# A long convolution on a folded signal and folded taps, in an eight-core mixer kernel

## The chip, the cores and the metric

The kernel runs on the 8 cores of one Trainium2 chip, all with the same program and each with its own order of the 256 tokens. The metric is device microseconds of the slowest core. Before the change three runs took 583.66, 604.47 and 581.82 us (median 583.66). The engines are TensorE (PE in the profile, its weight loads PEld), VectorE (DVE), ScalarE (ACT), GpSimd (POOL) and SyncE (SP, which here only issues transfers). A "record" is one line of TensorE's trace; a float32 matmul leaves two records.

## The reference

A first block mixes 256 tokens of width 1024, half by a two-sided mLSTM of four heads, half by a Hyena operator, and an MLP follows; a second block does attention, pooling and a mixture of retrieved experts. The change is in the Hyena half:

```python
def two_sided_fft_conv(u, k_fwd, k_bwd, bias):
    kern = jnp.concatenate([k_fwd, jnp.zeros_like(k_fwd[:1]), k_bwd[:0:-1]], axis=0)
    K = jnp.fft.rfft(kern, axis=0)
    U = jnp.fft.rfft(u, n=2 * S, axis=1)
    y = jnp.fft.irfft(U * K[None], n=2 * S, axis=1)[:, :S]
    return y + u * bias

filt = hyena_filters(S, ...)              # two sides, two orders, from a small sine network
z = cv[..., HV]                           # after a width-3 convolution
z = cv[..., HX1] * two_sided_fft_conv(z, filt[:, 0, 0], filt[:, 1, 0], fb[0])
z = cv[..., HX2] * two_sided_fft_conv(z, filt[:, 0, 1], filt[:, 1, 1], fb[1])
y_h = group_rms(z, 8, hyena_norm_w)
```

S is 256 and there are 512 channels. The transforms are products with cosine and sine matrices.

## The kernel before, in words

**The order.** Each engine's program is written out by hand, and semaphores join them; each engine works strictly in its own order. The first stage runs 28 steps `s` (`N_MIX`), each with one weight tile of 512 KB: `conv_tile` (24 matmuls of 256 columns, L508 to L510) or `value_tile`. A weight tile reaches TensorE through three engines: ScalarE rounds it in two halves (`round_half`, L1144), VectorE subtracts for the rest (`rest_half`, L1522; two tiles, `BY_GPSIMD`, are left to GpSimd, L2123), and only then may TensorE use it; there are two such pairs of buffers. ScalarE and VectorE handle tile s+1 at the top of step s. After a conv tile VectorE scales the sums (`conv_scale`, L1563), ScalarE adds the middle tap (L1175) and VectorE the two outer ones (`conv_sides`, L1552 and L1554, in the next step). Beside it VectorE accumulates streamed modulation tiles (`add_ada`, L1697 and L1700).

**The filters.** A sine network of three layers runs at steps 2 to 8 (`filter_layer` on TensorE, `fold_start` and `fold_end`, L1566 to L1583, on VectorE, `filter_sine`, L1180, on ScalarE). At steps 9 to 14 `make_taps` (L618) makes eight blocks of taps of 128 x 512, one per order, side and half of the lags, from 64 rows; `window_taps` (L1588) weights them. At steps 16 and 17 `mix_kernels` (L1593, L1594) makes sum and difference of the two sides, 1024 elements wide each.

**The transforms.** A spectrum has 256 frequencies, in two blocks `f` of 128. `forward` (L633) makes one block of the signal's spectrum: cosine and sine, each over both halves of the tokens, 4 matmuls of 128x512, or 8 records, of float32. It runs at steps 16 and 19 for the first convolution and at steps 23 and 24 for the second. `spectrum(o, n)` (L653) makes the five parts of the kernel's spectrum of order `o`, 2 matmuls each: n = 0 to 4 are spread over steps 17 to 21, and ScalarE copies each out of PSUM (L1190). `multiply_spectra` (L1626 to L1629) is the complex product, with its two additions on GpSimd (L2151, L2153). `inverse(t)` (L659) gives one half of the tokens from 4 matmuls (8 records). Both halves run at step 22; for the second convolution half 0 runs at step 26 and half 1 at step 27.

**The heads.** Each of four mLSTM heads goes `head_scores` (PE), `head_masks` (DVE, L1644), `head_exps` (ACT, L1201), `head_weights` (DVE, L1653), `head_products` (PE, L676 to L681), `head_divide` (DVE, L1665 to L1686, which ends by raising `hm_ready`). Heads 0 to 3 fall in steps 21 to 27.

**The end of the stage.** After the last step come `head_divide(3)`, `conv_sides(19)`, the transposes of the second gate (PE, L817), their copies (ACT, L1305), the heads' norm (ACT squares L1208 and root L1302, DVE L1803), then `turn_mixed(hm)` (PE, L823), `multiply_z2` (DVE, L1795), the group norm, `turn_mixed(z)`, and the eight output tiles. The transfers of tiles are planned by `plan_fetches`: each slot is refilled when its tile was used, in one order on SP's queue.

Two pieces of ScalarE's program matter below, steps 26 and 27 and the head of every step:

```python
for s in range(N_MIX):
    if s >= 3: round_tile(mix_at(s + 1))
    if s and mix_tile(s - 1)[0] == "conv": conv_middle(mix_tile(s - 1)[1])
    ...
    if s == 26: head_exps(2)
    if s == 27:
        head_exps(3)
        for h in range(3): square_head(h)
```

## Time and profile before

| | |
|---|---|
| profiled execution | 581.19 us |
| its span (slowest of 8 cores; 575.7 to 579.9) | 579.9 us |
| PE matmul busy | 521.2 us, 90% |
| DVE busy | 397.5 us, 69% |
| ACT busy | 287.4 us, 50% |
| POOL busy | 103.9 us, 18% |
| chain that ended last | PE 65%, DMA 16%, DVE 12%, ACT 4% |
| L633 (forward), L653 (spectra), L659 (inverses): records | 32, 40, 32 |
| mean granted TensorE clock, by core | 0.902 to 0.909 |

Busy time is summed per engine, so a share says how full an engine is and not what the span waits for. The chain is followed back from the last instruction through what released each step. The stage that the change touches ends at about 192 us of the span; the MLP and the second block fill the rest. The 1.3 us between the profiled execution's time and its span lie outside the instructions.

### The profile page before, as it was taken

The page shows a single profiled execution, that of the slowest core. Times are in us where ns is not written, and L with a number is a line of the kernel's source. Part 1 is how long each engine was busy: PE and PEld are TensorE (multiplying, and loading weights), DVE is VectorE, ACT ScalarE, POOL GpSimd, SP SyncE. Part 2 cuts the span into 40 slices and gives each one's busy share as a digit, 9 for nine tenths or more (in the row PEclk, how much of TensorE's full clock was granted, in tenths as well). Part 3 has the DMA queues.
Part 4 walks back from the last instruction along what each step waited for, and adds up shares of the span by engine and source line. Part 5 has one row for each costly group of instructions (what it writes and reads, how often), then busy time and mean ns, then how long its engine had stood idle before and what let it go on. Part 6 is the DMA issues. An engine that isn't in the chain of part 4 may idle for free.

```text
span 579.9 us, 9033 instructions; the slowest of 8 cores (575.7 to 579.9 us)
## 1 busy us (share of the span) xinstructions
PE 521.2 (90%) x3393; PEld 395.1 (68%) x3393; DVE 397.5 (69%) x743; ACT 287.4 (50%) x672; POOL 103.9 (18%) x115
## 2 busy tenths in 40 slices
PE   3999999999997999999999999999999777777773
PEld 3876766566775988999999999988777653222221
DVE  2888887577897757997887888468861585434433
ACT  4748333472455548999996555545452122111112
POOL 1000000120311211443340011012300052233300
PEclk9999999999999999999999999999999966555555
DMA  8878736456310597999899899761999659999993
GB/s 242 247 231 290 250 117 209 140 153 222 133 46 31 150 323 232 314 298 317 264 294 320 270 308 309 236 205 49 289 335 317 180 186 329 338 348 336 348 335 108
DMA packets 33627, 139.87 MB, mean 241 GB/s; under 512 B 3877, under 2 KB 4144, under 8 KB 29296
## 3 DMA queue, kind: packets, MB, share of 16 engines
q1 hardware_dynamic: 27648, 100.68, 53.5%
q0 software_dynamic: 5648, 38.26, 19.8%
q8 instruction: 27, 0.44, 0.3%
q10 hardware_dynamic: 288, 0.36, 0.3%
q14 instruction: 16, 0.13, 0.1%
HBM read 139.15 MB, written 0.13 MB: 240 GB/s over the span
## 4 chain that ended last, share of the span: by engine, by line
PE 65%; DMA 16%; DVE 12%; ACT 4%; issue 3%; SPq 0%; DVEq 0%; ACTq 0%
PE psum L552 19%; DMA experts<-in_experts,expert_i 14%; PE psum L551 9%; PE psum L508 6%; PE psum L510 6%; PE psum L509 6%; PE psum L653 3%; DMA mixT<-in_x 2%; PE psum L633 2%; PE psum L1113 1%; PE psum L618 1%; PE psum L1011 1%; PE psum L1002 1%; PE psum L659 1%; PE psum L823 1%
## 5 line engine op out<-in xcount | busy, mean ns | idle before, releaser
L1522 DVE TENSOR_TENSOR w_lo<-ring,w_hi 128x512 fp32r<-128x512 f32 x104 | 70.2, 714 | 22.4 <-ACT w_hi L1144 22.0
L552 PE MATMUL psum<-ff,w_hi 128*128 128x448 f32 x256 | 80.8, 374 | 0.0
L552 PE MATMUL psum<-h,w_hi 128*128 128x448 f32 x256 | 79.8, 375 | 0.0
L508 PE MATMUL psum<-h,w_hi 128*128 128x256 f32 (+1 forms) x256 | 76.5, 299 | 1.4 <-DVE w_lo L1522 0.6
L2027 DVE CUSTOM_DVE_ANT_0 experts<-experts,psum 128x1024 f32<-128x1024 f32 x32 | 39.0, 1221 | 53.5 <-DMA experts<-in_experts,expert_i 50.7
L509 PE MATMUL psum<-h,w_hi 128*128 128x256 f32 (+1 forms) x256 | 71.5, 279 | 0.0
L510 PE MATMUL psum<-h,w_lo 128*128 128x256 f32 (+1 forms) x256 | 71.5, 279 | 0.0
L1144 ACT CAST w_hi<-ring 128x512 fp32r<-128x512 f32 x106 | 61.1, 618 | 14.1 <-PE psum L510 8.6
L551 PE MATMUL psum<-ff,w_lo 128*128 128x224 f32 x248 | 66.5, 268 | 0.0
L551 PE MATMUL psum<-h,w_lo 128*128 128x224 f32 x224 | 60.2, 269 | 0.1
L1113 PE MATMUL psum<-experts,weigh 128*32 128x256 f32 x256 | 34.1, 626 | 26.1 <-ACT weigh L1500 25.7
L1522 DVE TENSOR_TENSOR w_lo<-ahead,w_hi 128x512 fp32r<-128x512 f32 x70 | 47.3, 711 | 14.5 <-ACT w_hi L1144 13.1
L508 PEld LDWEIGHTS psum<-h,w_hi 128*128 128x128 f32 x256 | 49.0, 191 | 9.8 <-issue 6.1
L2183 POOL DMA_INDIRECT experts<-in_experts,expert_i x32 | 30.1, 941 | 112.9 <-DVE expert_i L2067 55.7
L552 PEld LDWEIGHTS psum<-ff,w_hi 128*128 128x128 f32 x256 | 47.7, 188 | 3.7 <-issue 0.2
L509 PEld LDWEIGHTS psum<-h,w_hi 128*128 128x128 f32 x256 | 49.0, 191 | 1.2 <-issue 1.2
L510 PEld LDWEIGHTS psum<-h,w_lo 128*128 128x128 f32 x256 | 49.0, 191 | 0.0
L551 PEld LDWEIGHTS psum<-ff,w_lo 128*128 128x128 f32 x248 | 47.3, 191 | 1.3 <-issue 0.4
L552 PEld LDWEIGHTS psum<-h,w_hi 128*128 128x128 f32 x256 | 45.9, 189 | 3.4 <-issue 0.4
L1498 ACT ACTIVATE gelus<-dots 128x1 f32<-128x1 f32 x32 | 6.5, 203 | 81.2 <-DVE dots L2027 81.2
L1144 ACT CAST w_hi<-ahead 128x512 fp32r<-128x512 f32 x72 | 41.7, 621 | 6.2 <-PE psum L552 5.3
L551 PEld LDWEIGHTS psum<-h,w_lo 128*128 128x128 f32 x224 | 42.7, 191 | 0.9 <-DVE h L1863 0.4
(373 smaller groups left out, 991.9 us busy)
## 6 DMA issues: line engine op xcount, KB each, us to landing
ring<-in_tiles SPq DMA_DIRECT2D x71, 512.0 KB, 6.3
ahead<-in_tiles SPq DMA_DIRECT2D x68, 512.0 KB, 6.5
more_ring<-in_tiles SPq DMA_DIRECT2D x49, 512.0 KB, 6.1
const<-in_const POOLq DMA_DIRECT2D x1, 1504.0 KB, 10.0
mixT<-in_x SPq DMA_DIRECT2D x2, 512.0 KB, 9.5
const<-in_const POOLq DMA_DIRECT2D x2, 512.0 KB, 7.8
xT<-in_x_kept SPq DMA_DIRECT2D x1, 896.0 KB, 9.1
ks<-in_filt_w POOLq DMA_DIRECT2D x1, 512.0 KB, 7.1
```

What stands on the lines that cost most here:

```text
L508: mm(out, weight[0], moving[0], start=start, stop=False, skip_group_check=skip)
L509: mm(out, weight[0], moving[1], start=False, stop=False, skip_group_check=skip)
L510: return mm(out, weight[1], moving[0], start=False, stop=stop, skip_group_check=skip)
L551: mm(banks[bank][:, KEPT_COLS], w[1], both[:, 0, :], start=False, stop=False)
L552: step = mm(banks[bank][:, 0:2 * KEPT], w[0], both, start=begin, stop=last and c == DC - 1)
L633: step = mm(banks[(6, 7, 3, 4)[b]][:, :], mat[:, t, chunk(f)], z[:, t, :], start=t == 0, stop=t == TT - 1)
L653: step = mm(banks[(2, 5)[i % 2]][:, :], matrix(t), src[:, o, t, :], start=t == 0, stop=t == TT - 1)
L1113: step = mm(banks[4][quarter_rows(q), 0:QUARTER], weigh[:, i, :], experts[i % BUFFERS][:, 1, quarter(q)], start=i == 0, stop=i == STAGES * ...
L1144: nc.scalar.copy(w_hi[:, turn(j) % 2, half(n)], tile_of(j)[:, half(n)]).then_inc(tile_rounded, 1)
L1522: tt(w_lo[:, turn(j) % 2, half(n)], tile_of(j)[:, half(n)], w_hi[:, turn(j) % 2, half(n)], ALU.subtract).then_inc(rest_by_vector, 1)
L2027: nc.vector.tensor_tensor_reduce(in_rows, in_rows, psum[:, HALF * spread_bank(i):HALF * (spread_bank(i) + 2)], 1.0, 0.0, ALU.mult, ALU.add ...
L2183: nc.gpsimd.indirect_dma_start(experts[b][:, :, :].rearrange("p a n -> p (a n)"), None, experts_d, bass.IndirectOffsetOnAxis(expert_i[:, s ...
```

## The change

The signal and the taps are folded about the middle of the 256 positions before they are transformed: z(t) + z(255-t) and z(t) - z(255-t), for 128 values of t. Even and odd frequencies, now the two blocks, then need 128 rows each in place of 256.

- `forward(f)`: 2 matmuls in place of 4, four times. `spectrum`: n = 2 and n = 4 take 1 matmul in place of 2, for both orders. The first inverse keeps its 8 matmuls, both at step 22; the second (`inverse_in_parts`) makes an even and an odd part with 4 matmuls, all at step 26, and nothing is left at step 27.
- New on VectorE: `fold_z` at step 7, two operations of 512 elements; `fold_taps`, two of 512 per order, in place of `mix_kernels`, two of 1024 per order; `fold_z1`, two of 512 after the first inverse; sum and difference of the two parts of the second inverse after `conv_sides(19)`, two of 512. The second gate is read from PSUM, so ScalarE's two copies of it go.
- New on ScalarE: a signed copy of the hidden layer behind the third sine, and TensorE's first taps wait for it; reversed copies of the first gate (step 13) and of the second gate (before and between the last squares); a copy of the odd part (`q_part`) at the end of step 26, behind a wait for the second inverse.
- The last sine layer has 128 rows in place of 64, so that the taps come from 128 rows.
- On GpSimd: the bias is added to the taps by two one-row additions in place of two transfers; the third transfer of constants (1600 KB in place of 1504 KB) is issued after the third sine in place of the first; its rest of output tile 1 waits for `hm_ready` 4.
- Two slots of the stream are opened at steps 5 and 15 in place of 18, and other PSUM banks are used at the end. TensorE waits for `z2_ready` after the first `turn_mixed`, and for all four heads before it.

The diff, cut to its core:

```diff
-               PLACE["mix", 18]: [(slot, "kernels_mixed") for slot in AHEAD_OF[0:2]],
+               PLACE["mix", 5]: [(AHEAD_OF[1], None)],
+               PLACE["mix", 15]: [(AHEAD_OF[0], "taps_made")],
...
-        def forward(z, f):
-            for b, mat in ((2 * f, fwd_cos), (2 * f + 1, fwd_sin)):
-                for t in range(TT):
-                    step = mm(banks[(6, 7, 3, 4)[b]][:, :], mat[:, t, chunk(f)], z[:, t, :], start=t == 0, stop=t == TT - 1)
-            step.then_inc(forward_done, 1)
+        def forward(f):
+            mm(banks[(6, 3)[f]][:, :], z_cos[:, f, :], zx[:, 0, f, :], start=True, stop=True)
+            mm(banks[(7, 4)[f]][:, :], z_sin[:, f, :], zx[:, 0, 1 - f, :], start=True, stop=True).then_inc(forward_done, 1)
...
+            if n in (2, 4):
+                nc.tensor.wait_ge(folded, taps_folded[o])
+                matrix, src = (kernel_even_sin, taps_minus[o]) if n == 2 else (kernel_odd_sin, kd[:, o, 1, :])
+                mm(bank, matrix, src, start=True, stop=True).then_inc(spec_summed, 1)
+            else:
+                matrix = {0: kernel_even, 1: kernel_last, 3: kernel_odd}[n]
+                for t in range(TT):
+                    step = mm(bank, matrix[:, t, :], ks[:, o, t, :], start=t == 0, stop=t == TT - 1)
+                step.then_inc(spec_summed, 1)
...
+        def inverse_in_parts():
+            for b, (first_part, second_part) in enumerate((((inv_cos, yr, 0), (inv_sin, yi, 1)), ((inv_sin, yi, 0), (inv_cos, yr, 1)))):
+                for n, (mat, y, f) in enumerate((first_part, second_part)):
+                    step = mm(banks[6 + b][:, :], mat[:, f, :], y[:, f, :], start=n == 0, stop=n == 1)
+                step.then_inc(back_done, 1)
...
             if s == 26:
                 ...
                 nc.tensor.wait_ge(spec_multiplied, 2 * TT)
-                inverse(0)
+                inverse_in_parts()
                 head_products(2)
             if s == 27:
                 head_products(3)
-                inverse(1)
...
             act(hid[rows_of, :], hid[rows_of, :], ACT.Sin).then_inc(filt_sin, 1)
+            if n == 2:
+                nc.scalar.wait_ge(filt_sin, 3)
+                act(hid_signed[:, 1:T], hid[:, 1:T], ACT.Identity, scale=sign).then_inc(hid_ready, 1)
...
             if s == 26:
                 head_exps(2)
+            if s == 26:
+                nc.scalar.wait_ge(back_done, 2 * TT)
+                nc.scalar.copy(q_part, banks[7][:, :]).then_inc(z_copied, 1)
             if s == 27:
                 head_exps(3)
...
         round_tile(mix_at(N_MIX + 1))
+        reverse_gate2(0, 3)
         load_table(ACT.Sqrt)
+        reverse_gate2(3, 1)
         square_head(3)
...
-        def mix_kernels(o):
-            ...
+        def fold_taps(o):
+            nc.vector.wait_ge(taps_windowed, 4 * o + 4)
+            tt(taps_minus[o], kd[:, o, 0, :], kd[:, o, 1, :], ALU.subtract).then_inc(folded, 1)
+            nc.vector.wait_ge(folded, taps_folded[o] - 1)
+            tt(kd[:, o, 1, :], kd[:, o, 0, :], kd[:, o, 1, :], ALU.add).then_inc(folded, 1)
+
+        def fold_z():
+            nc.vector.wait_ge(conv_left, HC)
+            for dst, op in ((z_plus, ALU.add), (z_minus, ALU.subtract)):
+                step = tt(dst, cv[:, 0:HC, 0:P], cv[:, 0:HC, T - 1:P - 1:-1], op)
+            step.then_inc(folded, 1)
...
+        def fold_z1():
+            ...
+            tt(zx[:, 0, 0, :], prod[:, 0, :], prod[:, 1, :], ALU.add)
+            tt(zx[:, 0, 1, :], prod[:, 0, :], prod[:, 1, :], ALU.subtract).then_inc(folded, 2)
...
         conv_sides(19)
+        nc.vector.wait_ge(z_copied, 5)
+        for t, op in enumerate((ALU.add, ALU.subtract)):
+            tt(zx[:, 1, t, :], banks[6][:, :], q_part, op).then_inc(vector_chain, 1)
+            y_parts = chain()
...
+        nc.gpsimd.wait_ge(filt_sin, 3)
+        nc.gpsimd.memset(hid[FILTER_HIDDEN:P, 0:1], 0.0).then_inc(hid_ready, 1)
         nc.gpsimd.wait_ge(filt_sin, 1)
         nc.gpsimd.wait_ge(taps_loaded, 32)
         nc.gpsimd.dma_start(c1[:, windows:N_CONST1], const1_d[:, windows:N_CONST1]).then_inc(taps_loaded, 16)
...
+        nc.gpsimd.wait_ge(hm_ready, M_HEADS)
         rest_tile(BY_GPSIMD[1])
```

## Rows read from the trace of the kernel before

**Rows 1.** Stretches: from:to, length, busy us of PE, PEld, DVE, ACT, POOL; clock, DMA.

```profile
130.00:151.00 21.00, 21.00 (x103) 13.95 (x102) 15.19 (x36) 6.33 (x14) 0.00 (x0) 1.00 0.62 203
151.00:178.00 27.00, 25.84 (x132) 17.46 (x130) 26.18 (x68) 16.35 (x44) 10.25 (x8) 1.00 0.24 79
```

**Rows 2.** Chain that ended last, in order of time: start, us, what.

```profile
84.52 3.43 PE psum L633 x8
129.93 6.87 PE psum L659 x16
```

**Rows 3.** Timeline, s = 8 to 10: start, us, instruction, count, idle before.

```profile
46.71 1.29 DVE L1522 TENSOR_TENSOR w_lo<-ring,w_hi 128x512 fp32r<-128x512 f32 x2 [0.59 <-ACT w_hi L1144]
52.67 1.29 DVE L1522 TENSOR_TENSOR w_lo<-ring,w_hi 128x512 fp32r<-128x512 f32 x2 [0.99 <-ACT w_hi L1144]
51.71 0.42 ACT L1180 ACTIVATE hid<-hid 64x256 f32<-64x256 f32 x1 [0.77 <-DVE hid L1583]
52.18 1.12 PE L618 MATMUL psum<-ks,hid 64*128 64x512 f32 x2 [0.79 <-ACT hid L1180]
```

**Rows 4.** Timeline, s = 19: sigmoid, copy, second forward transform.

```profile
105.62 1.26 ACT L1273 ACTIVATE og<-psum,rstd_col 128x512 f32<-128x512 f32 x2
106.78 0.58 ACT L1190 COPY spec_i<-psum 128x512 f32<-128x512 f32 x1
106.94 3.70 PE L633 MATMUL psum<-scratch,const 128*128 128x512 f32 x8 [1.16 <-ACT og L1273]
```

**Rows 5.** Timeline, s = 22 to 24: first inverse, heads, convolution tile.

```profile
136.83 0.69 DVE L1633 TENSOR_TENSOR scratch<-psum,scratch 128x512 f32<-128x512 f32 x1 [2.74 <-PE psum L659]
145.40 0.28 DVE L1654 SCALAR_TENSOR_TENSOR wts<-psum,wts 128x128 f32<-128x128 f32 x1
150.80 0.42 DVE L1563 TENSOR_TENSOR square<-psum,rstd 128x256 f32<-128x256 f32 x1 [1.57 <-PE psum L510]
146.39 0.39 PE L676 MATMUL psum<-v_sb,wts 128*128 128x129 f32 x2
```

**Rows 6.** Timeline, s = 26 to 27: second inverse and ScalarE beside it.

```profile
164.54 3.70 PE L659 MATMUL psum<-cv,const 128*128 128x512 f32 x8
164.75 1.13 ACT L1144 CAST w_hi<-ahead 128x512 fp32r<-128x512 f32 x2
...
167.92 0.69 ACT L1201 ACTIVATE wts<-wts,ccol 128x128 f32<-128x128 f32 x2 [1.54 <-DVE wts L1644]
170.28 0.22 DVE L1665 SCALAR_TENSOR_TENSOR dens<-psum,guard 128x2 f32<-128x2 f32 x2
```

**Rows 7.** Timeline: VectorE beside GpSimd, twice.

```profile
157.91 1.26 POOL L2153 TENSOR_TENSOR cv<-cv,mixT 128x512 f32<-128x512 f32 x1
...
174.52 2.50 POOL L2123 TENSOR_TENSOR w_lo<-ahead,w_hi 128x512 fp32r<-128x512 f32 x2 [10.75 <-ACT w_hi L1144]
158.05 1.41 DVE L1552 SCALAR_TENSOR_TENSOR cv<-square,cols,cv 128x255 f32<-128x255 f32 x1
...
175.89 1.40 DVE L1686 TENSOR_TENSOR mixT<-mixT,og 128x256 f32<-128x256 f32 x1
```

**Rows 8.** Timeline after the last head.

```profile
177.22 0.47 DVE L1552 SCALAR_TENSOR_TENSOR cv<-square,cols,cv 128x255 f32<-128x255 f32 x1
180.13 3.27 PE L823 MATMUL psum<-const,mixT 128*128 128x224 f32 x16 [0.77 <-DVE mixT L1803]
```

**Rows 9.** First matmuls, and stretches around a later idle TensorE.

```profile
8.56 3.70 PE L578 MATMUL psum<-mixT 128*128 128x256 f32 x8 [8.56 <-DMA mixT<-in_x]
462.00:466.00 4.00, 0.00 (x0) 0.00 (x0) 3.69 (x12) 0.22 (x1) 0.00 (x0) 1.00 0.02 4
469.00:476.00 7.00, 6.98 (x32) 5.90 (x33) 5.31 (x24) 0.76 (x3) 4.70 (x5) 0.50 0.91 284
476.00:480.00 4.00, 3.97 (x36) 3.24 (x34) 3.76 (x12) 1.23 (x2) 0.94 (x1) 0.97 0.97 293
```

**Rows 10.** DMA issues of the page.

```profile
const<-in_const POOLq DMA_DIRECT2D x1, 1504.0 KB, 10.0
```

More of the change, by code:

```diff
@@ L616, in make_taps @@
                 nc.tensor.wait_ge(taps_windowed, n)
[L617 to L619 removed]
+            mm(banks[5][:, :], (hid, hid_signed)[d][:, chunk(t)], f4[:, half(order)], start=True, stop=True).then_inc(taps_made, 1)
         def turn_z(n):
[L622 removed]
+            nc.tensor.wait_ge(*((reversed_copy, 1) if n else (folded, z_folded)))
             for t in range(TT):
@@ L1302, in scalar_program @@
         act(head_sums[:, :, :], head_sums[:, :, :], ACT.Sqrt, bias=eps_col, scale=1.0 / P).then_inc(head_root, 1)
-        for t in range(TT):
-            nc.scalar.wait_ge(gate2_turned, t + 1)
-            nc.scalar.copy(gate2[:, t, :], banks[t][:, :]).then_inc(gate2_copied, 1)
         def round_mixed(c, bank, gain_of):
@@ new lines, in constants @@
+    alt = (-1.0) ** lanes
+    even, odd = 2 * lanes, 2 * lanes + 1
+    z_cos = np.concatenate([np.cos(angle(odd, even)), np.cos(angle(odd, odd))])
+    z_sin = -np.concatenate([np.sin(angle(odd, even)), np.sin(angle(odd, odd))])
+    inv_cos, inv_sin = (2 * np.concatenate([a[:P].T, a[P:].T]) / (2 * T) for a in (z_cos, z_sin))
+    inv_cos[0] = 1.0 / (2 * T)
+    inv_sin[0] = -alt / (2 * T)
+    inv_back = -np.concatenate([inv_sin[:P], inv_cos[P:]])
+    z_sin[:P, 0] = -alt
+    taps = np.cos(angle(2 * tap_of, even))
@@ L2258, in constants @@
+    last = taps.copy()
+    last[:, 0] = (-1.0) ** tap_of
+    odd_taps = np.cos(angle(2 * tap_of, odd))
+    even_sin, odd_sin = -np.sin(angle(2 * lanes, even)), -np.sin(angle(2 * lanes, odd))
+    odd_sin[0] = -np.sin(angle(np.array([2 * P]), odd))[0]
     tri_mask = np.concatenate([np.where(lanes[:, None] <= lanes, 0, NEG), np.where(lanes[:, None] >= lanes, 0, NEG)], axis=1)
     const1 = pack(CONST1, N_CONST1, {
-        "emb": emb, "window": by_tile(window), "fwd_cos": by_tile(cos), "fwd_sin": by_tile(sin_nyq),
```

220 lines of the change are left out of this document (117 added, 103 removed).

## The prediction

> **What bounds the kernel now.** I read the stretches first, to see which engine is full where; then the chain, for the price of a transform; then the timelines of the four engines side by side, at each place where the change puts or takes something. From 130 to 151 us TensorE is busy 21.00 of 21.00 us and VectorE 15.19; from 151 to 178 VectorE is busy 26.18 of 27.00 [rows 1]. So the stage changes hands: until s = 24 TensorE's order sets the pace, and behind it VectorE's. The seam shows in one row: at 150.80 VectorE has waited 1.57 us for TensorE's sums [rows 5], and it does not wait that long again before 178. Work taken from TensorE ahead of the seam can move the end; work taken behind it can't.
>
> **What goes from TensorE.** 8 records of a forward transform hold the chain for 3.43 us, 16 of the first inverse for 6.87 [rows 2], so a record costs 0.43. Gone are 16 records of forward, 8 of the spectra and 8 of the second inverse: 32 x 0.43 = 13.7 us of busy time. By place: forward at s = 16 1.71; one matmul each at s = 18, 19, 20 and 21, 3.43; forward at s = 19 1.71; at s = 23 and 24 1.71 each; the inverse at s = 27 3.43. The last two, 5.1 us, lie behind the seam and count nothing.
>
> **What comes ahead of it.** Two 512-wide operations of VectorE with both inputs in SBUF take 1.29 us as a pair [rows 3]. `fold_z` at s = 7 costs such a pair, less the 0.59 that VectorE idled before the next rest at 46.71: about 0.6 of delay, which runs through the third layer to the sine at 51.71. Behind the sine the signed copy and its own wait hold ScalarE another 0.45 (0.32 to 0.42 for the sine of the same width, and a semaphore). TensorE stood idle 0.79 for that sine, and the next rest idled 0.99 for ScalarE's rounding [rows 3]. So all passes: +1.05 us. Rows 64 to 128 cost nothing: lanes run side by side. `fold_taps` is half of `mix_kernels`, and VectorE has room there, so 0; the bias rows, the reversed copy of the first gate and the early slots: 0, behind VectorE's and ScalarE's idle time. The third transfer of constants took 10.0 us [rows 10]; issued at 53 it lands near 64, and it is first read at 84. That one I cost at nothing; without the cover of the five ring slots it would be a late tile, bounded by one landing less than the slack, 0 to 3 us.
>
> **How much arrives.** At s = 19 TensorE waits 1.16 us for the sigmoids [rows 4], which wait for the sum made right after that step's tile. Ahead of that sum lie forward at s = 16 and one matmul: 2.57 - 1.05 = 1.5 us early. The matmul between sum and sigmoid wins only idle time. Then forward 1.71 and two matmuls 1.71: the first inverse starts 4.9 us early. VectorE multiplies its second half (136.83, released by TensorE) and now folds, +1.3: it runs 3.6 us early through modulation, masks, tile rest and head weights, and ends the weights of head 1 at 145.4 + 0.2 - 3.6 = 142.0. `head_products(1)`, at 146.39 before, waits for these: 4.4 us early. Of forward at s = 23 thus hardly anything arrives. Tile 24 follows, and the seam with it: **-4.4 us**.
>
> **What comes behind the seam.** (a) The copy of the odd part. ScalarE comes to it at 164.75, in the old times, and waits for the second inverse, 164.54 + 3.70 = 168.24. Its start is set by VectorE's spectral products, so a faster TensorE does not advance it. The copy takes 0.48 to the next start [rows 4], and only then comes the rounding of the first output tile, which began at 164.75: now 168.7, 3.95 late. Behind it stand the middle tap and `head_exps(3)`, which had 1.54 us of idle before them [rows 6]: 2.4 late, at 170.3. VectorE waits for them twice, with the tile's rest and with the last head's weights; `head_divide(2)` moves from 170.28 to 172.65. **+2.4**. (b) GpSimd's rest of output tile 1 went beside `head_divide(3)`, and L1686 took 1.40 us where 256 elements else take 0.4: that 1.0 comes back. Now GpSimd begins when that operation ends, beside `conv_sides(19)`. L1552 took 1.41 beside GpSimd and 0.47 alone [rows 7, 8]; the first outer tap goes ahead, the second meets the first half of the 2.50 us: +1.1 (0 to 1.25). Net +0.1. (c) VectorE's sum and difference, 1.25 us, come ahead of the heads' norm; beside them ScalarE's last squares and root now stand behind the reversed copy of the last block, 1.3 us in all. The two overlap; less the 0.2 between the norm's last operation and TensorE's start at 180.13, **+1.0**. The gate's two copies go, but TensorE then waits for the norm alone.
>
> The Trainium skill, SBUF — State Buffer, section "Who interferes with whom", says that VectorE with two SBUF inputs and GpSimd reading SBUF exclude each other for a whole instruction. The 1.41 against 0.47 agrees. By that rule the second outer tap waits a full half, 1.25 us, and sum and difference, which have one input in PSUM, wait for nothing; the sum would be 0.15 us higher.
>
> (d) The clock. TensorE ends its last head product at 172.65 + 1.4 = 174.05 and then has nothing, the inverse of s = 27 being gone, until `conv_sides(19)` ends near 180.7: 6.6 us. In the one such stretch of the trace it did nothing from 462 to 466, and afterwards the granted clock was 0.50, that is 1.2 in place of 2.4 GHz, with 6.98 of 7.00 us busy, before it came back (0.97) [rows 9]. At the start 8 records of 256 columns take 3.70 us, half speed, and the clock is up after that [rows 9]. `turn_mixed(hm)`, 3.27 us at full clock [rows 8], would run at half for 3.7 to 7 us: +1.9 to +3.3, or 0 if the clock doesn't fall. I take **+2.4**, between the two rows.
>
> **The sum.** -4.4 + 2.4 + 0.1 + 1.0 + 2.4 = +1.5 us, on the profiled execution's own 581.19: 582.7. That execution lies 2.5 below the median of the three runs, which a run of 604 lifts; the other two are 581.82 and 583.66, so 582.7 is also about what a quiet median would show. All of this is small: two per cent, about what a measurement of this kernel can tell from no change, is 11.7 us, and the seam lets through at most 8.6 of the 13.7.
>
> **Rivals.** (1) The clock holds. The four transposes of the gate and the late start decide it; for it, the clock stayed 1.00 through the shorter gaps from 130 to 178 [rows 1]. Then -0.9: 580.3. Chance 0.2. (2) The second inverse doesn't hold ScalarE. TensorE might reach it earlier if the spectral products were earlier; against it, VectorE is full there, 26.18 of 27 [rows 1]. Without (a) there is no long idle and no (d): -4.4 + 1.1 = -3.3, and -6 if VectorE follows TensorE more closely at s = 23: 575 to 578. Chance 0.19. (3) Transfers: the later 1.6 MB meet the ring's loads of steps 12 to 15. A tile late by 1 to 3 us, ahead of the seam, all of it arrives: 584 to 586. Chance 0.07. (4) Slower than the bound: the clock, once down after the idle, stays down through the output tiles. These are eight tiles of 24 matmuls on TensorE, from 184 to 213 us; at half clock each us busy costs one more. It decides from about 12 us of low clock; price 12 to 20 us: 595 to 602. For it, 7 us full of work did not bring it back; against it, the next 4 had 0.97 [rows 9]. Chance 0.03. (5) The change doesn't take the records away: the matrices are half as tall in the diff, so 0.01. My forecast, 581.5 to 585, has 0.5.
>
> The range reaches from 576.5, inside rival 2, to 586.5, which takes in rival 3, the upper bound of (d) and a quiet run as high as 583.66 before. Faster by over 2% would need 570, more than the seam lets through: 0.01. Slower by over 2%: rival 4 and what I haven't seen, 0.04. Within: 0.95.
>
> **What would show it.** PE records of forward 16, of the spectra 32, of the inverses 24; PE busy near 507 plus the low clock's share. The first taps start about 1 us later than 52.18. The first inverse starts near 124.9, VectorE's L1563 of step 24 near 146.4, its wait for TensorE under 1.2 us. ScalarE shows an idle of some 3.4 us before the copy of the odd part, released by TensorE, and `head_exps(3)` waits for no mask. An L1554 of over 1 us beside GpSimd, TensorE idle 6 to 7 us ahead of the gate's transposes, and L823 at half pace show (b), (c) and (d). The prediction is wrong if the first `turn_mixed` starts before 177 us or if the end comes under 577.

## The result: 0.4% slower, and the profile after

| | kernel before | changed kernel |
|---|---|---|
| six timed runs each, median | 583.04 us | 584.68 us |
| range | 581.29 to 604.47 | 583.26 to 585.50 |
| profiled execution, its span | 581.19, 579.9 | 585.5, 584.2 |
| matmul records, TensorE busy | 3393, 521.2 us | 3361, 511.7 us |
| second turned tiles, mean of 8 cores | 187.7 us | 190.7 us |
| first expert query tile, mean of 8 cores | 449.5 us | 452.4 us |

The ratio is 1.0038, 95% interval [1.0022, 1.0053]: 2.2 us slower, a loss that is small and real. I forecast 582.7 us. The time lies in the range that I gave, but I worked the +1.5 us on an execution of 581.19 and called its end "about what a quiet median would show". The median is 583.04, so the same sum says 584.5, and 582.7 reads as a small gain where the kernel lost.

In some executions of any of these kernels the cores of one die show a lower granted clock and the time is some per cent longer; the ratios leave these out, and the session of e9 to e12, in which the kernel before ran at 600 us, gives no ratio.

The 32 records are gone. The last rows of the table tell where the loss lies. From the second turned tiles (`turn_mixed(z)`, near 190 us) to the first expert query tile (the first weight tile of the expert queries, near 450 us) the cores take 261.8 us in both kernels, and from there to the end 128.7 (before) and 128.9. So the loss arises ahead of 193 us.

The stretches of the slowest core after (core 0); the columns are stretch, its length, busy time and count of PE, PEld, DVE, ACT and POOL, granted clock, DMA share, GB/s:

```profile
50.00:54.00 4.00, 2.15 (x16) 1.86 (x16) 2.38 (x7) 2.62 (x5) 0.40 (x2) 1.00 0.96 295
54.00:58.00 4.00, 3.89 (x9) 2.48 (x8) 3.85 (x7) 2.36 (x6) 0.22 (x1) 0.58 1.06 318
140.00:144.00 4.00, 1.78 (x5) 0.74 (x4) 3.89 (x14) 3.98 (x10) 0.00 (x0) 0.92 0.74 247
144.00:148.00 4.00, 4.00 (x25) 4.00 (x24) 2.85 (x7) 0.54 (x1) 0.00 (x0) 0.65 0.37 149
172.00:176.00 4.00, 1.15 (x11) 0.95 (x9) 3.76 (x16) 2.13 (x9) 0.00 (x0) 1.00 0.44 133
176.00:180.00 4.00, 0.71 (x4) 0.71 (x5) 3.90 (x9) 2.71 (x9) 2.48 (x2) 0.69 0.00 0
180.00:184.00 4.00, 3.05 (x11) 2.52 (x11) 3.12 (x6) 0.46 (x3) 0.37 (x1) 0.50 0.00 0
184.00:188.00 4.00, 4.00 (x14) 3.59 (x12) 1.35 (x3) 1.34 (x3) 0.00 (x0) 0.53 0.01 4
```

The clock column falls three times, and each time a stretch stands before it in which TensorE has little to do. I call a stretch with a granted clock under 1.00 a dip. The pauses, from the timeline of TensorE on the same core (start, duration, what, idle before and its releaser):

```profile
53.63 1.13 PE L628 MATMUL psum<-f,hid 128*128 128x512 f32 x2 [1.85 <-ACT spec_r L1207]
59.21 1.02 PE L628 MATMUL psum<-f,hid 128*128 128x512 f32 x2
79.16 1.12 PE L628 MATMUL psum<-f,spec_r 128*128 128x512 f32 x2 [1.36 <-DVE kd L1626]
106.74 1.12 PE L644 MATMUL psum<-scratch,const 128*128 128x512 f32 x2 [2.02 <-ACT og L1307]
143.45 0.80 PE L699 MATMUL psum<-v_sb,wts 128*128 128x129 f32 x2 [2.22 <-DVE wts L1704]
144.04 0.64 PE L700 MATMUL psum<-v_sb,wts 128*128 128x129 f32 x2
149.33 1.02 PE L644 MATMUL psum<-scratch,const 128*128 128x512 f32 x2
179.29 1.12 PE L841 MATMUL psum<-const,cv 128*128 128x128 f32 x4 [6.14 <-DVE cv L1590]
182.21 6.00 PE L847 MATMUL psum<-const,mixT 128*128 128x224 f32 x16 [0.95 <-DVE mixT L1860]
192.53 0.65 PE L847 MATMUL psum<-const,scratch 128*128 128x224 f32 x2 [1.37 <-DVE scratch L1880]
```

The first line answers to the 52.18 of [rows 3] with its idle of 0.79, the fourth (`forward` at s = 19) to [rows 4], the head products to the 146.39 of [rows 5], the turned tiles to [rows 8]. The products of head 1 run at 0.64 us for two records where the undisturbed ones take 0.39; the second taps follow the first by 5.6 us where core 1 needs 4.1; the turned tiles take 6.00 us in place of 3.27.

The pauses are the same on all eight cores (1.85 to 1.87 us ahead of the first taps, 2.2 ahead of the products of head 1), the dips are not: behind the first pause the clock falls on cores 0, 2 and 6, behind the second on cores 0, 1, 3, 4 and 7. That gives their price inside one kernel. From the first taps to `forward` of s = 24, core 5, without a dip, takes 92.95 us (two rows below); core 2, with the first dip, 93.95; core 1, with the second, 94.51; core 0, with both, 95.70.

```profile
53.80 1.12 PE L628 MATMUL psum<-f,hid 128*128 128x512 f32 x2 [1.86 <-ACT spec_r L1207]
146.75 1.02 PE L644 MATMUL psum<-scratch,const 128*128 128x512 f32 x2
```

In the tail stands what the prediction described: ScalarE waits 3.42 us ahead of the copy of q (the first row), the exponentials behind it wait for nothing, the last head's operation (L1736), which stood beside GpSimd before, is back at 0.43 us, and the second outer tap (L1590) now meets GpSimd. Sum and difference (L1846) take 1.27 us as a pair beside the same GpSimd instruction. ScalarE, VectorE, GpSimd, core 0:

```profile
167.03 0.59 ACT L1329 COPY spec_i<-psum 128x512 f32<-128x512 f32 x1 [3.42 <-PE psum L682]
169.06 0.69 ACT L1228 ACTIVATE wts<-wts,ccol 128x128 f32<-128x128 f32 x2
177.01 0.43 DVE L1736 TENSOR_TENSOR mixT<-mixT,og 128x256 f32<-128x256 f32 x1
177.35 0.48 DVE L1588 SCALAR_TENSOR_TENSOR cv<-square,cols,cv 128x255 f32<-128x255 f32 x1
177.87 1.37 DVE L1590 SCALAR_TENSOR_TENSOR cv<-square,cols,cv 128x255 f32<-128x255 f32 x1
177.52 2.85 POOL L2178 TENSOR_TENSOR w_lo<-ahead,w_hi 128x512 fp32r<-128x512 f32 x2 [15.02 <-DVE mixT L1736]
179.16 1.27 DVE L1846 TENSOR_TENSOR scratch<-psum,spec_i 128x512 f32<-128x512 f32 x2
```

And in the front stands what it did not describe. GpSimd adds the bias to one row, and VectorE's rest of a tile, 1.28 us when alone, takes 2.38 beside it:

```profile
61.12 1.59 POOL L2204 TENSOR_TENSOR ks<-ks,og 1x512 f32<-1x512 f32 x1 [6.89 <-DVE ks L1626]
60.87 2.38 DVE L1558 TENSOR_TENSOR w_lo<-ring,w_hi 128x512 fp32r<-128x512 f32 x2
74.19 2.24 POOL L2204 TENSOR_TENSOR ks<-ks,og 1x512 f32<-1x512 f32 x1 [11.48 <-DVE ks L1626]
75.22 2.37 DVE L1558 TENSOR_TENSOR w_lo<-ring,w_hi 128x512 fp32r<-128x512 f32 x2
```

### The profile page after: what moved, and what is told of

Same layout as the page of the kernel before. It is cut to its first block, busy times and chain, and to the rows that moved or that the text cites. A ratio compares the mean times of both kernels' runs of the same rounds, so it can differ in the third digit from the quotient of the medians.

```text
span 584.2 us, 8983 instructions; the slowest of 8 cores (577.2 to 584.2 us)
## 1 busy us (share of the span) xinstructions
PE 511.7 (88%) x3361; PEld 393.9 (67%) x3361; DVE 401.4 (69%) x749; ACT 288.5 (49%) x675; POOL 107.7 (18%) x118
## 4 chain that ended last, share of the span: by engine, by line
PE 63%; DMA 16%; DVE 14%; ACT 3%; issue 3%; SPq 0%; DVEq 0%; ACTq 0%
PE psum L563 18%; DMA experts<-in_experts,expert_i 14%; PE psum L562 8%; PE psum L519 6%; PE psum L521 5%; PE psum L520 5%; DMA ring<-in_tiles 2%; PE psum L669 2%; PE psum L847 2%; PE psum L1136 1%; DVE w_lo L1558 1%; PE psum L1034 1%; PE psum L676 1%; PE psum L1025 1%; PE psum L628 1%
## 5 line engine op out<-in xcount | busy, mean ns | idle before, releaser
L1558 DVE TENSOR_TENSOR w_lo<-ring,w_hi 128x512 fp32r<-128x512 f32 x104 | 72.4, 734 | 23.7 <-ACT w_hi L1167 23.3
## 6 DMA issues: line engine op xcount, KB each, us to landing
const<-in_const POOLq DMA_DIRECT2D x1, 1600.0 KB, 11.3
```

What stands on the lines that cost most here:

```text
L1558: tt(w_lo[:, turn(j) % 2, half(n)], tile_of(j)[:, half(n)], w_hi[:, turn(j) % 2, half(n)], ALU.subtract).then_inc(rest_by_vector, 1)
```

## The experiments

Theory: the changed kernel pays for pauses of TensorE that its removed records used to fill, because the granted clock falls behind them; beside it stand the copy of q (term a) and, unforeseen, GpSimd's bias rows. Rival: the dips lie under waits for other engines and cost nothing, and the two structural terms are all of it.

The table counts, in each profiled execution, the cores whose granted clock was under 1.00 in some stretch of 4 us. "Stage" is the time from the first taps to the second turned tiles and "query" the start of the first expert query tile, both in us and in the mean of the cores. The stage is the cleaner mark: the first taps themselves stand at 51.2 us in the execution of the kernel before and at 51.9 in e15, which does the same work up to there.

| kernel | at 54 | at 104 | at 144 | at 160 | at 180 | stage | query | ratio to before |
|---|---|---|---|---|---|---|---|---|
| before | 0 | 0 | 0 | 0 | 4 | 136.5 | 449.5 | 1 |
| changed | 3 | 0 | 5 | 1 | 8 | 137.2 | 452.4 | 1.0038 |
| e1_q_late | 3 | 2 | 5 | 1 | 8 | 135.5 | 450.2 | 1.0001 [0.9988, 1.0014] |
| e2_busy | 0 | 6 | 0 | 1 | 8 | 136.7 | 451.1 | 1.0066 [1.0042, 1.0090] |
| e3_no_bias | 5 | 7 | 5 | 3 | 8 | 137.9 | 452.2 | 1.0008 [0.9992, 1.0023] |
| e4_early | 0 | 7 | 2 | 0 | 8 | 138.1 | 451.2 | 1.0038 [1.0021, 1.0055] |
| e5_fill | 0 | 0 | 0 | 0 | 0 | 133.9 | 449.1 | 1.0015 [0.9999, 1.0032] |
| e6_before_fill | 0 | 0 | 0 | 0 | 0 | 136.5 | 449.9 | 1.0028 [1.0015, 1.0041] |
| e7_q_dve_bias | 5 | 5 | 4 | 1 | 8 | 135.2 | 449.7 | 0.9992 [0.9974, 1.0011] |
| e8_tail_fill | 6 | 1 | 6 | 1 | 0 | 134.9 | 449.5 | 1.0023 [1.0004, 1.0042] |
| e14_after_fill_again | 0 | 0 | 0 | 0 | 0 | 133.4 | 447.8 | 0.9958 [0.9943, 0.9973] |
| e15_before_fill_sized | 0 | 0 | 0 | 0 | 0 | 135.7 | 449.3 | 1.0006 [0.9997, 1.0015] |
| e16_fill_q | 0 | 0 | 0 | 0 | 0 | 131.0 | 445.5 | 0.9909 [0.9895, 0.9923] |
| e13_best_again | 0 | 0 | 0 | 2 | 0 | 130.0 | 444.1 | 0.9884 [0.9865, 0.9903] |
| e17_best_no_parts | 0 | 0 | 0 | 1 | 0 | 129.8 | 443.8 | 0.9902 [0.9884, 0.9919] |

The filling below is `keep_busy(bank, n)`: n matmuls of 128x128x128 on ones into a quarter of a PSUM bank, whose sums nobody reads. The kernel before has this helper already, for its later stages.

**e1_q_late: the copy of q behind the last exponentials.**

```
-            if s == 26:
-                nc.scalar.wait_ge(back_done, 2 * TT)
-                nc.scalar.copy(q_part, banks[7][:, :]).then_inc(z_copied, 1)
             if s == 27:
                 head_exps(3)
+                nc.scalar.wait_ge(back_done, 2 * TT)
+                nc.scalar.copy(q_part, banks[7][:, :]).then_inc(z_copied, 1)
```

> The copy of q from bank 7 to SBUF moves in ScalarE's program from ahead of head_exps(3) to behind it. Theory (the copy's wait for the second inverse holds the last head's exponentials, the prediction's term a): in the changed kernel ScalarE idles 3.42 us ahead of the copy and TensorE 6.14 us ahead of the gate transposes; both shrink, the transposes start about 2.4 us earlier, and the time is 582.3 us, 2.4 below the changed kernel's 584.7. Rival (something else is as late, VectorE's last head or the norms): the idle before the transposes stays over 5 us and the time is 584 to 585. If the copy, now late, holds the y parts instead, VectorE shows an idle ahead of them that is 0 now.

Measured: 581.24 beside 581.65 (each time, the second number is the kernel before in the same session). By the ratios that is 0.37% less than the changed kernel, 2.2 us; the stage is 1.7 us shorter. Core 0, ScalarE and TensorE:

```profile
165.31 0.70 ACT L1228 ACTIVATE wts<-wts,ccol 128x128 f32<-128x128 f32 x2 [1.52 <-DVE wts L1693]
167.00 0.57 ACT L1330 COPY spec_i<-psum 128x512 f32<-128x512 f32 x1
175.57 0.66 PE L841 MATMUL psum<-const,cv 128*128 128x128 f32 x4 [4.37 <-DVE cv L1589]
```

The copy now waits for nothing and nothing waits for it. Term a is confirmed in size and place. The pause ahead of the gate's transposes shrinks from 6.14 to 4.37 us, and the clock still falls at 180 on all eight cores.

**e2_busy: 6, 7 and 18 filling matmuls in three of the pauses.**

```
             if s == 9:
+                keep_busy(2, 6)
                 nc.tensor.wait_ge(hid_ready, 2)
...
                 forward(0)
+                nc.tensor.wait_ge(conv_scaled, 15)
+                keep_busy(1, 7)
                 head_products(1)
...
                 head_products(3)
+                nc.tensor.wait_ge(conv_scaled, 19)
+                keep_busy(1, 18)
```

> Matmuls on ones, whose sums nobody reads, stand in the three places where the changed kernel's TensorE waits and its granted clock then falls on most cores: 6 ahead of the first taps (idle 1.85 us), 7 ahead of the products of head 1 (idle 2.22 us), 18 ahead of the gate transposes (idle 6.14 us). Nothing else is changed. Theory (the missing gain is lost to the clock that falls behind these gaps): the granted clock stays 1.00 in 54 to 58, in 142 to 148 and from 178 on; 1.4 us comes back at the taps, 1 to 2 at step 23, 1.6 to 2.7 in the output tiles; time 579.5 to 582. Rival (the dips fall under waits for other engines and cost nothing): the clock stays up, and the time is 584 to 585.

Measured: 585.02 beside 581.65, from three executions. No gain; neither expectation is met. The dips at 54 and 144 are gone from every core, but six cores now dip at 104, behind the pause of 2.02 us that had cost the changed kernel nothing, and 2.1 us of the last pause were left unfilled. The tail's dip remains on all. The stage is 0.5 us shorter than in the changed kernel; why the time is nevertheless 0.3% longer the trace does not show.

**e3_no_bias: GpSimd's additions left out.**

```
-            tt(ks[0:1, o, 0, :], ks[0:1, o, 0, :], bias_row[:, o, :], ALU.add).then_inc(hid_ready, 1)
```

> GpSimd's two additions of the filter bias to one row of the folded taps are left out (the bias isn't added). Theory: each of them, one partition x 512, holds VectorE's port while a rest of VectorE takes 2.37 us in place of 1.28; without them these rests take 1.28 us, TensorE's taps at 79 us don't wait 1.36 us, and the time is about 1.3 us lower, 583.4. Rival (VectorE has slack there): the rests are shorter and the time stays at 584.7.

Measured: 582.13 beside 581.65, 0.3% under the changed kernel. The wait of 1.36 us ahead of the last taps is gone: on the cores without a dip at 54 the last taps follow the first by 22.9 us, 24.3 in the changed kernel. But seven of its cores now dip at 104, and the stage as a whole is no shorter (137.9 against 137.2). So e3 shows the 1.4 us at the taps, and its gain in time is not shown to come from them.

**e4_early: the first taps earlier.** The signed copy goes to s = 9, `fold_z` from s = 7 to s = 10, the first taps wait for the sine alone.

> The first taps no longer wait for the signed copy of the hidden layer: ScalarE makes it a step later, for taps(2), and VectorE folds z at step 10 in place of step 7. Theory (the two operations ahead of the first taps cost the prediction's 1.05 us, and the idle of 1.85 us that they make lets the clock fall): TensorE's idle ahead of the first taps is 0.8 us or less, no granted clock under 1.00 in 54 to 58 on any core, taps(1) starts 1.4 us nearer to taps(0); in all 1 to 2.5 us, time 582.2 to 583.7. Rival (VectorE's later folding gives it back, or forward waits for something else): the taps start earlier and forward(0) at step 16 doesn't; time 584.7.

Measured: 583.48 beside 581.65, the changed kernel's ratio to the digit. The pause ahead of the taps is 1.05 us (0.8 was expected) and the dip at 54 is gone, as the theory said; then seven cores dip at 104. Core 2, same columns as above:

```profile
52.00:56.00 4.00, 3.39 (x13) 2.29 (x14) 3.13 (x6) 3.89 (x8) 0.62 (x2) 1.00 0.89 264
104.00:108.00 4.00, 2.54 (x5) 1.15 (x5) 1.97 (x4) 3.41 (x7) 2.05 (x2) 0.80 0.06 25
108.00:112.00 4.00, 4.00 (x26) 3.83 (x25) 0.04 (x1) 0.00 (x0) 0.00 (x0) 0.77 0.00 0
144.00:148.00 4.00, 4.00 (x22) 4.00 (x22) 3.15 (x10) 0.87 (x1) 0.00 (x0) 0.58 0.33 133
```

So one cured pause proves nothing: here the next unfilled one took the dip. The test has to fill all of them together.

**e5_fill, e6_before_fill, e8_tail_fill: all pauses, and all too much.** Filling matmuls stand in six places of the changed kernel with the late copy (e5: 13, 14, 16, 12, 30, 6), in two of the kernel before (e6: 8, 6), and in the last two of the changed kernel with the late copy (e8: 30, 6).

> The changed kernel with the copy of q behind head_exps(3), and matmuls on ones that nobody reads in all six places where TensorE then still waits: 13 ahead of the first taps (idle 1.86 us), 14 ahead of forward(1) at step 19 (2.01), 16 ahead of the products of head 1 (2.23), 12 ahead of the scores of head 2 (1.69), 30 ahead of the gate transposes (4.34), 6 ahead of the first turned tiles (0.95); each takes 0.12 us. Theory (what the removed records gave beside their sums was an engine that never paused, and the changed kernel pays for the pauses with 2 to 5 us of halved clock): no core's granted clock falls between 48 and 190 us; against the same kernel without the fill, 581.2 us beside a before of 581.65, 2 to 4 us lower: 577.5 to 579.5. Rival (dips lie under waits for the other engines): the clock stays up and the time stays within 1 us of 581.2. A second rival: the fill only moves the dip to a place behind 190 us, and the time stays too.

> The kernel before with the same filling in its own two pauses of the tail: 8 ahead of the gate transposes (idle 1.06 us on core 0), 6 ahead of the first turned tiles (0.77). Theory: its clock falls at 178 to 186 us on cores 0, 1, 5 and 6, which costs these cores 0.7 to 1.6 us (second turned tiles at 188.5 where cores 3 and 7 have 186.8); with the fill no core's clock falls there, and the time is 0.5 to 1.5 us under the kernel before. Rival: the time stays within 0.3 us.

> As the kernel that fills all six pauses, but with the last two alone (30 ahead of the gate transposes, 6 ahead of the first turned tiles). Theory: the clock stays up from 172 to 190 us on all cores, which gives back the 1.3 to 2.7 us that the turned tiles take longer at the lower level (4.6 to 6.0 us in place of 3.3); the dips at 54, 104 and 144 us stay; time 579 to 580 beside a before of 581.65. Rival (dips moved, not removed): a dip stands later, in the output tiles, and the time stays at 581.2.

Measured: 584.30, 585.13 and 583.97 beside 583.47: all three expectations of a gain are missed. The clock stays up from 48 to 190 us on all cores of the first two and from 150 on all but one of the third, and still no time is won. Two things stand against it. My size was wrong: 30 of them are 60 records and 6.86 us, 0.23 each, not 0.12, so the fill itself became a delay; the gate's transposes follow the products of head 3 by 8.0 us where e1 has 5.9. The stage of e5 is 2.9 us longer than that of e16 below, which differs in the size of the fill alone. Yet it is 1.6 us shorter than that of e1, and the rest of the loss lies in the last stage, from the first query tile to the end: there these three took 130.5, 131.9 and 131.1 us where the others took 127.2 to 129.4.

**e7_q_dve_bias, e10_q_dve_again: both repairs without fill.** Beside the late copy, the two bias additions go to VectorE, ahead of the folding of the taps:

```
             nc.vector.wait_ge(taps_windowed, 4 * o + 4)
+            nc.vector.wait_ge(early_loaded, 16 * 5)
+            tt(ks[0:1, o, 0, :], ks[0:1, o, 0, :], bias_row[:, o, :], ALU.add)
```

> The copy of q behind head_exps(3), and the two bias additions on VectorE, ahead of the folding of the taps, in place of GpSimd (the bias is added as it should be). Theory (GpSimd's additions held VectorE's rests at 60.9 and 75.2 us): rests of 1.28 us, two additions of about 0.6 us on VectorE at steps 16 and 17 where TensorE doesn't wait for it; time 1 to 1.7 us under the kernel with the late copy alone: 579.6 to 580.3 beside a before of 581.65. Rival (the additions on VectorE delay ccol or the folded taps, and spectrum(0, 0) waits): the time stays at 581.2 or above.

Measured: 0.9992, against e1's 1.0001: the time can't tell them apart, and the gain of 1 to 1.7 us that I expected is not shown; the query tile stands 0.5 us earlier. The repetition took 595.05 beside 600.32.

> The late copy and the bias additions on VectorE without a fill, again, as the partner of the filled one on the same chip. Theory and rival agree on it: 0.1 to 0.2% under the kernel before (0.9992 [0.9974, 1.0011] in the first comparison), second turned tiles at 184.7 to 190 us by the number of dips of the core, first expert query tile 129 us ahead of the end.

**e11_after_fill, e14_after_fill_again: the changed kernel, its pauses filled in the right size, nothing else.** 7, 8, 8, 6, 25 and 3 filling matmuls.

> The changed kernel as it is, copy of q and bias additions where it has them, with its six pauses filled in the right size (25 ahead of the gate transposes, whose pause is 6.14 us here; the others 7, 8, 8, 6 and 3). Theory (two thirds of the 2.9 us by which the changed kernel reaches the expert queries later come from the clock): no dips between 48 and 190 us, first expert query tile at 449.5 in the mean of the cores, as in the kernel before, where the changed kernel has 452.4. The time, by the same amount, 0 to 0.1% over the kernel before; rival (last stage slower when the clock is held): 0.3 to 0.5% over it, although the tile is early.

> The changed kernel with its pauses filled and nothing else, once more for the same reason. Theory: the first expert query tile stands 1.4 us ahead of the kernel before (448.1 against 449.5); ratio 0.996 to 0.999, so that the clock alone turns the changed kernel from 0.4% slower to 0.1 to 0.4% faster. Rival: ratio 1.001 or above.

Measured: 579.02 both times; e14 beside 581.18, ratio 0.9958. Core 0 of e14, stretches, then TensorE:

```profile
52.00:56.00 4.00, 3.60 (x15) 2.23 (x14) 2.78 (x5) 3.60 (x8) 0.62 (x2) 1.00 0.97 326
144.00:148.00 4.00, 4.00 (x26) 3.04 (x24) 2.85 (x11) 0.74 (x1) 0.00 (x0) 1.00 0.30 95
180.00:184.00 4.00, 3.97 (x30) 3.79 (x28) 3.00 (x6) 2.38 (x5) 0.00 (x0) 1.00 0.02 4
169.32 5.75 PE L584 MATMUL psum<-const 128*128 128x128 f32 x50
178.46 3.29 PE L856 MATMUL psum<-const,mixT 128*128 128x224 f32 x16 [1.06 <-DVE mixT L1870]
```

Nothing but the filling is changed, and the ratio falls from 1.0038 to 0.9958 (each to 0.0015): holding the clock is worth 0.8%, 4.7 us, and turns the changed kernel from 0.4% slower to 0.4% faster. The traces account for 3.9 of them: the stage falls from 137.2 to 133.4 us, 1.4 by the dips at 54 and 144, 0.2 by the one at 160, 2.2 at the turned tiles and 0.1 just ahead of them. From the first taps to `forward` of s = 24 every core now takes 93.0 us, as core 5 of the changed kernel did without a dip. So the rival falls.

**e15_before_fill_sized: the same for the kernel before** (4 and 3).

> The kernel before with its two pauses of the tail filled in the right size (4 and 3 matmuls on ones of 0.23 us). Theory: its dip at 178 to 186 us costs four of its cores 1.6 us at the second turned tiles, and the slowest cores set the time: ratio 0.997 to 0.999. Rival: 1.000 to 1.001. In both cases the changed kernel with the fill and its two repairs stays ahead of it by more than 0.8%, if it is the change that brings the gain and not the fill.

Measured: 581.75 beside 581.18, 1.0006. Its dip on four cores is gone, and it gains nothing in time: the rival's number. The stage is 0.8 us shorter (its turned tiles take 7.7 us to the second ones on every core, where the four cores with a dip took 9.4), and the trace does not say where these 0.8 us went; in this one execution the last stage took 129.4 us in place of 128.7. So the fill as such is worth nothing to the kernel before, and the 0.4% by which e14 is ahead of it are the change's, which the fill lets through.

**e9_best, e13_best_again: fill, late copy, additions on VectorE** (16 ahead of the gate's transposes).

> Late copy of q, bias additions on VectorE, and the fill of all six pauses in the size that the trace of the first filled kernel gives (each matmul on ones is two records of 0.115 us, so 0.23 us and not 0.12): 7 ahead of the first taps, 8 ahead of forward(1), 8 ahead of the products of head 1, 6 ahead of the scores of head 2, 16 ahead of the gate transposes, 3 ahead of the turned tiles. Theory (fill held the clock, but was twice too long): no dip between 48 and 190 us, the gate transposes no later than 5.9 us behind the products of head 3 (8.1 in the too long fill), second turned tiles at 184 to 185 us on every core (187.5 in the mean of the same kernel without fill), and with a last stage that takes what it takes otherwise the time is 2 to 3 us under that kernel. Rival (the last stage, whose DMA engines are busy for over 0.95 of it, starts together on all cores and takes longer, 130.5 to 132 us behind the first expert query tile in place of 127.5 to 129, as in the three kernels with a fill so far): half of the gain or all of it goes there, and the time equals that of the kernel without fill.

> The kernel with the late copy of q, the bias additions on VectorE and the fill in its right size, once more, because the kernel before ran at 600 us beside its first measurement. Theory (its first expert query tile stands at 444.3 us in the mean of the cores, 5.2 us ahead of the kernel before, and the last stage takes 127.4 us behind it): 575 to 577 us beside a before of 581 to 583.5, ratio 0.987 to 0.991. Rival (the last stage takes the gain): ratio 0.995 to 1.0.

Measured: 575.27, and again 574.91 beside 581.18, ratio 0.9884: the fastest kernel of the study, 1.2% under the kernel before and 1.5% under the changed one. Core 0 of e13: stretches, then TensorE:

```profile
52.00:56.00 4.00, 3.60 (x17) 2.32 (x16) 2.44 (x6) 3.60 (x7) 0.62 (x2) 1.00 0.86 252
144.00:148.00 4.00, 4.00 (x25) 3.04 (x24) 3.00 (x12) 1.81 (x3) 0.16 (x1) 1.00 0.35 131
180.00:184.00 4.00, 2.63 (x19) 2.45 (x18) 2.17 (x5) 0.62 (x2) 0.00 (x0) 1.00 0.01 4
51.08 1.72 PE L584 MATMUL psum<-const 128*128 128x128 f32 x14
53.10 1.13 PE L628 MATMUL psum<-f,hid 128*128 128x512 f32 x2 [0.29 <-ACT spec_r L1218]
167.64 3.74 PE L584 MATMUL psum<-const 128*128 128x128 f32 x32
172.19 0.66 PE L851 MATMUL psum<-const,cv 128*128 128x128 f32 x4 [0.81 <-DVE cv L1600]
175.01 3.29 PE L857 MATMUL psum<-const,mixT 128*128 128x224 f32 x16 [1.06 <-DVE mixT L1872]
182.63 2.54 PE L857 MATMUL psum<-const,scratch 128*128 128x224 f32 x12 [1.37 <-DVE scratch L1892]
```

Pauses of up to 1.4 us remain and cost no clock on this core; the turned tiles take 3.29 us, the second ones start 9.9 us earlier than on core 0 of the changed kernel. The length of a pause alone does not decide, though: in the kernel before, all eight cores pause for 1.03 to 1.06 us ahead of the gate's transposes and four of them dip behind it, and two cores of e13 dip at 160 behind no pause of over 0.9 us.

**e16_fill_q: the fill and the late copy.**

> The changed kernel with its pauses filled and the late copy of q, the bias additions still on GpSimd. It divides the 0.74% between the kernel with the fill alone (0.9958) and that with the fill and both repairs (0.9884). Theory: the copy of q gives its 2.1 us of the first experiment and the bias additions 1.3 to 2.1: ratio 0.992, first expert query tile at 445.7 to 446.2 in the mean. Rival (with the clock held, the bias additions fall into slack): ratio 0.9884 to 0.9895.

Measured: 0.9909. From 0.9958 the copy gives 0.49% (2.9 us; the stage says 2.4), from here to 0.9884 the additions 0.25% (1.5 us). The intervals of the last two ratios overlap, but the traces have the same size: from the first taps to the last, 24.3 us here and 22.9 in e13 on every core.

**e12_no_parts, e17_best_no_parts: the sum and difference and the copy of q left out**, in the changed kernel and in that of e13.

```
-        for t, op in enumerate((ALU.add, ALU.subtract)):
-            tt(zx[:, 1, t, :], banks[6][:, :], q_part, op).then_inc(vector_chain, 1)
```

> The copy of q and the two operations that make the parts of y (sum and difference of bank 6 and q) are left out, so that the second convolution's output is not made; everything else as in the changed kernel. Theory (terms a and c of the prediction, +2.4 and +1.0, are both on the path): the second turned tiles stand 3.4 us earlier than in the changed kernel (187.3 in place of 190.7 in the mean), and the time is 0.5 to 0.6% lower than its 1.0038, 0.998 of the kernel before. Rival (the parts of y hide behind ScalarE's last squares and root): only term a comes back, 2.1 us, as with the late copy: 1.000.

> The kernel with the fill and the bias additions on VectorE, and the copy of q and the two operations that make the parts of y left out (the second convolution's output is not made). With the clock held it settles term c. Theory (by the trace of the first such kernel, where the turned tiles start 3.0 us behind the first gate transpose as with the parts): the parts hide behind ScalarE's last squares and root; ratio 0.987 to 0.990, as with them. Rival (term c, +1.0, is on the path): 0.9865 or less, and the turned tiles 1 us nearer to the gate transposes.

Measured: the first gives only its trace; the second has 0.9902, no less than 0.9884 with the operations. VectorE and ScalarE of e12, core 2:

```profile
173.31 0.30 ACT L1338 ACTIVATE head_sums<-head_sums,const 128x8 f32<-128x8 f32 x1
173.71 0.20 DVE L1848 RECIPROCAL head_sums<-head_sums 128x8 f32<-128x8 f32 x1 [1.36 <-ACT head_sums L1338]
```

Where the two operations stood, VectorE now waits 1.36 us for ScalarE's root. In both the turned tiles start 2.9 to 3.0 us behind the first transpose of the gate, with the operations 2.8 to 2.9.

## Why the prediction was right or wrong

The sum, term by term, as differences from the kernel before in us, in the mean of the eight cores:

| | forecast | changed kernel | clock held (e14) |
|---|---|---|---|
| start of the first taps | +1.05 | +2.2 | +1.4 |
| first taps to `forward` of s = 24 | -5.45 | -4.1 | -5.5 |
| from there to the first turned tiles: (a), (b), (c) | +3.5 | +3.5 | +3.2 |
| first to second turned tiles: (d) | +2.4 | +1.3 | -0.9 |
| sum | +1.5 | +3.0 | -1.7 |

**The gain of the front, -4.4: this is the term that failed.** It is the first two rows together. The sentence behind it stands under rival 1: "the clock stayed 1.00 through the shorter gaps from 130 to 178" [rows 1]. It did on core 2, whose rows I read, in a kernel in which TensorE hardly pauses (38.84 us busy of 40 from 100 to 140 and 10 of 10 from 140 to 150); on four other cores it fell to between 0.86 and 0.90 in 176 to 180 already there. I worked out that TensorE would wait at s = 9 and before the products of head 1, and priced those waits at their length; what I asked of the 6.6 us of term d, what the clock does behind it, I did not ask of them. The clock fell behind them on three and on five cores, for 1.0 to 1.2 and for 1.6 us, 1.4 in the mean of all. At the products of head 1 the changed kernel is 2.9 us early and with the clock held 4.1, where I wrote 4.4. The wait ahead of the first taps grew by 1.06 us as forecast (1.85 for 0.79); the rest of the +2.2 is no wait that I can name, and the executions differ by 0.7 us there without any change.

**The base.** I added the +1.5 to an execution of 581.19, and the median of the kernel before is 583.04. That alone makes a loss read as a gain. I also wrote that two per cent is about what a measurement can tell; the interval here is 0.15% to either side, so the sign of 2 us counts.

**Two things I costed at nothing.** The bias rows collide with VectorE's rests as the GpSimd rest does with the outer tap. I used that very row (1.41 against 0.47) one paragraph further on; the operation has one partition, and I took it for small. It takes 1.59 to 2.24 us, of which about 1.2 are its own and the rest is its wait for VectorE (an estimate: it ends at 62.71, and VectorE's first 0.64 us of the pair that starts at 60.87 end at 61.51). It costs 1.4 us at the taps. Against it, "rows 64 to 128 cost nothing" was too modest: two tap records from 64 rows took 1.12 us, from 128 rows at full clock 1.02 in five pairs of eight, and without the collision (e13) the last taps follow the first by 22.9 us, 24.6 before. The two nearly cancel, so that the front of e14 comes out as forecast is partly luck.

**(a) +2.4, right:** 2.2 us in e1, 2.9 in e16. **(b) +0.1, right:** the 1.0 us came back (0.43 for 1.40) and went again (1.37 for 0.47). The Trainium skill, SBUF — State Buffer, section "Who interferes with whom", says that a VectorE instruction with two SBUF inputs contends with a GpSimd instruction that reads SBUF, that this is an exclusive lock, and that a VectorE instruction with at most one SBUF input does not contend. The trace agrees: the outer tap, which started 0.35 us behind GpSimd, took 1.37 us, sum and difference, with one input in PSUM, took 1.27 as a pair, and beside the bias row the pair with both inputs in SBUF took 2.38 for 1.28. **(c) +1.0, right in size, with two equal arms:** the turned tiles start 2.9 us behind the gate's transposes, 1.9 before. e17 shows that the sum and difference are not what holds it: without them the distance is the same. The other arm runs over ScalarE, the reversed copy and the last squares behind it; that it holds the tiles alone follows from VectorE's wait for the root. **(d) +2.4, right in kind:** the clock fell at 180 on every core, and the first turned tiles to the second take 9.8 us in the mean of the cores, 7.7 at full clock: +2.1. But core 2 was my base, and four other cores of the kernel before had such a dip already (9.4 us), so that in the mean the change adds only 1.3.

**The sum.** The front gave 2.6 us less than forecast and term d cost 1.1 less, and the time of 584.68 lies 0.2 from the 584.5 that the sum gives on the right base. That nearness is luck: two errors of opposite sign, and medians that differ by 1.6 us where the profiled executions differ by 3.0 at the second turned tiles. **Rivals:** 1 (the clock holds, 0.9 us under the kernel before) is what e14 made on purpose, 2.4 us under it. 2 did not come by itself. e1 took its wait away, and the condition that I had tied to it, no long idle and no (d), did not hold: the pause stayed at 4.37 us, all cores dipped, and the time was 581.2 where the rival had 575 to 578. 3: the constants landed in 11.3 us, and TensorE waits nowhere over 0.9 us from 80 to 104 us. 4 is out: the clock was back at 188 us.

**Open.** Why the last stage took 130.5 to 131.9 us in the three kernels with the too long fill. The DMA engines are busy for 0.98 to 0.99 of it (480 to 570 us), but so they are in the kernel before (0.98) and in e7 (0.99), which took 128.7 and 128.9. All three ran in one session, in which the kernel before too was about 2 us slower (583.47) than beside e1, e14 and e16 (581.18 to 581.65); e7 ran in it as well, and the ratios are taken within it, so that explains at most a part. How the dips choose among pauses and cores was not settled either, only that filling or shortening one let the next take it.

## What to carry to other kernels

When work is taken from a TensorE that is hardly ever idle, look at all the pauses that open, not only at the one that ends the stage. Waits of 1.9 to 2.2 us were enough here to halve the clock for some 3 us behind them on three and five cores of eight, and together with the dip at the end of the stage they turned 0.4% of gain into 0.4% of loss. If the removed work was what kept TensorE busy, put a cheap fill in its place, sized from a trace of the same matmul and ended ahead of the release, and try it in all pauses at once. Add a forecast difference to the median and not to one execution. And judge a GpSimd operation by its elements per partition: here one partition of 512 elements held VectorE up about as long as 128 partitions did.

## What the runs showed that I had not expected

- A one-partition GpSimd operation of 512 elements took 1.59 to 2.24 us, its own waiting included, and stretched VectorE's pair of 512-wide operations from 1.28 to 2.38.
- A pause of 2.02 us at s = 19 cost no core its clock in the changed kernel, and cost seven of eight in e4, where the pause ahead of the first taps had shrunk.
- On equal work and equal pauses the cores of one execution differ in whether the clock falls; without a dip their stages agree within 0.1 us.
- A 128x128x128 fp32 matmul on ones counts as two records and 0.23 us.
- Two fp32 tap records took 1.12 us from 64 rows and, in five pairs of eight, 1.02 from 128.
